# Hybrid RWKV-7 and attention block on eight cores: feed-forward chunks in two pieces, scores normalised on ScalarE, three orders changed

## The diff under test

Four edits, in one diff.

- **Two pieces**: from chunk 3 on, ScalarE rounds each chunk of 4096 columns in two instructions of 2048, each with its own signal, and VectorE subtracts in two. TensorE waits for the first piece at the head of the chunk and for the second in its middle (k=4 of 8 for gate and up; the third of four k, in the first half, for down). Chunks 0 to 2 and the last one stay whole.
- **Own keys ahead of the lanes**: at t=0 VectorE's `drained(0)` stands before `lanes(2, 0)`, no longer behind it.
- **Scores on ScalarE**: VectorE makes the inverse sums only (`inverse_sums`), and earlier in t=5. ScalarE multiplies head by head: heads 0 to 2 ahead of the low half of `us`, heads 3 to 7 behind its high half. `weights_across(p)` waits for 2p+2 heads.
- **Two orders**: at t=5 VectorE does `lanes(7, 0)` before `corner_mask(1, 6)`. At t=6 TensorE does `corners(1, 7)` behind slot 0, no longer before it.

```diff
+        WHOLE = 3
+        def parts_of(f):
+            a = columns(f) // PIECE
+            return [slice(0, a)] if f < WHOLE else [slice(q, q + 1) for q in range(a)]
+
+        def parts_before(f):
+            return sum(len(parts_of(g)) for g in range(f))
...
         def chunk_high(act, f):
...
-            a = n // PIECE
-            act.activation(high_pieces(f)[:, 0:a, :], fraw[i][:, 0:a, :], ACT.Copy).then_inc(s_fhi, 1)
+            for q in parts_of(f):
+                act.activation(high_pieces(f)[:, q, :], fraw[i][:, q, :], ACT.Copy).then_inc(s_fhi, 1)
 
         def chunk_low(eng, f, signal):
...
-            eng.wait_ge(s_fhi, f + 1)
-            eng.tensor_tensor(flo[i][:, 0:a, c], fraw[i][:, 0:a, c], high_pieces(f)[:, 0:a, c].bitcast(F32), ALU.subtract
-                              ).then_inc(signal, 1)
+            for j, q in enumerate(parts_of(f)):
+                eng.wait_ge(s_fhi, parts_before(f) + j + 1)
+                eng.tensor_tensor(flo[i][:, q, c], fraw[i][:, q, c], high_pieces(f)[:, q, c].bitcast(F32), ALU.subtract
+                                  ).then_inc(signal, 1)
...
-        SCORED = 4
+        SCORED, AHEAD = 4, (5,)
+        EARLY = (1, 2, 3, 4, 5)
...
             def weights_across(p):
-                pe.wait_ge(s_pn, 1)
+                pe.wait_ge(s_pn, 2 * p + 2)
...
                 if not last:
                     bs = keys_into_state(t)
-                    if t:
+                    if t in EARLY:
                         corners(pe, 1, nxt, 3)
...
                 fill(t, 0)
+                if 0 < t < LAST and t not in EARLY:
+                    corners(pe, 1, nxt, 3)
...
+            def normalised(*hs):
+                act.wait_ge(s_rcp, 1)
+                for h in hs:
+                    act.activation(sc[:, h, :], sc[:, h, :], ACT.Copy, scale=st8[:, 6, h:h + 1]).then_inc(s_pn, 1)
...
                 if t == SCORED + 1:
                     exps(6, 7)
+                    normalised(0, 1, 2)
...
                 if t == SCORED + 1:
+                    normalised(3, 4, 5, 6, 7)
                     weights(0)
...
-            def normalised():
+            def inverse_sums():
                 dve.wait_ge(s_exp, H + 1)
                 order(dve.tensor_tensor(st8[:, 6, :], st8[:, 5, :], st8[:, 4, :], ALU.add))
                 dve.reciprocal(st8[:, 6, :], st8[:, 6, :]).then_inc(s_rcp, 1)
-                dve.wait_ge(s_rcp, 1)
-                dve.tensor_tensor(sc[:, :, :], sc[:, :, :], st8[:, 6, :].unsqueeze(2).to_broadcast([P, H, BAND]), ALU.mult
-                                  ).then_inc(s_pn, 1)
...
+                if t + 2 < NT and t in AHEAD:
+                    lanes(dve, t + 2, 0)
                 if not last:
                     corner_mask(dve, 1, nxt)
+                if t == SCORED + 1:
+                    inverse_sums()
                 if attend:
                     scores(0)
-                if t + 2 < NT:
+                if t == 0:
+                    drained(mine[0])
+                if t + 2 < NT and t not in AHEAD:
                     lanes(dve, t + 2, 0)
-                drained(mine[0])
+                if t:
+                    drained(mine[0])
...
-                if t == SCORED + 1:
-                    normalised()
-                    corner_mask(dve, 2, nxt)
...
-                if not last and t != SCORED + 1:
+                if not last:
                     corner_mask(dve, 2, nxt)
...
-            def ready(f):
-                pe.wait_ge(s_flo, f if f else 1)
-                if f:
-                    pe.wait_ge(s_flop, 1)
+            def ready(f, q):
+                if q < len(parts_of(f)):
+                    pe.wait_ge(s_flo, parts_before(f) + q if f else 1)
+                    if f:
+                        pe.wait_ge(s_flop, 1)
 
             def gate_up(f):
-                ready(f)
                 b = B.claim(pe, ("gu", f), 2 + f % 3)
                 for k in range(KD):
+                    if k % (KD // 2) == 0:
+                        ready(f, k // (KD // 2))
...
                 for n, k in enumerate(DOWN[m]):
+                    if half == 0 and n % 2 == 0:
+                        ready(f, n // 2)
...
-                ready(NGU + m)
                 mm = down(m, 0)
```

More of the change, by code:

```diff
@@ L944, in chunk_high @@
                 B.result(act, ("out", 1))
-            a = n // PIECE
-            act.activation(high_pieces(f)[:, 0:a, :], fraw[i][:, 0:a, :], ACT.Copy).then_inc(s_fhi, 1)
+            for q in parts_of(f):
+                act.activation(high_pieces(f)[:, q, :], fraw[i][:, q, :], ACT.Copy).then_inc(s_fhi, 1)
         def chunk_low(eng, f, signal):
             i, n = f % len(RAW), columns(f)
-            a, c = n // PIECE, slice(0, PIECE)
-            eng.wait_ge(s_fhi, f + 1)
-            eng.tensor_tensor(flo[i][:, 0:a, c], fraw[i][:, 0:a, c], high_pieces(f)[:, 0:a, c].bitcast(F32), ALU.subtract
-                              ).then_inc(signal, 1)
+            c = slice(0, PIECE)
+            for j, q in enumerate(parts_of(f)):
+                eng.wait_ge(s_fhi, parts_before(f) + j + 1)
+                eng.tensor_tensor(flo[i][:, q, c], fraw[i][:, q, c], high_pieces(f)[:, q, c].bitcast(F32), ALU.subtract
+                                  ).then_inc(signal, 1)
         s_inv16t, s_img2t = sem("inverse_rows_made"), sem("inverse_rows_landed")
```

## What the kernel has to compute

```
h = rmsnorm(x);  proj = h @ w_in
  RWKV-7 group: 8 heads x 64, a state of 64x64 per head carried over the tokens
     S = S*w_t + sa*(kk_t*a_t) + v_t*k_t          o_t = S r_t
  attention group: 8 query heads, 2 key heads, chunks of 64, each sees its own and the chunk before
     m = max(scores, sink)
     probs = exp(scores - m) / (sum(exp(scores - m)) + exp(sink - m))
x = x + concat(o_rwkv, o_attn) @ w_out
gate, up = rmsnorm(x) @ w_gate_up;   x = x + (silu(gate)*up) @ w_down       (inner width 2816)
out = rmsnorm(x)
```

## Where the time went without the edit

| what | value |
|---|---|
| device time, runs shown | 446.9 and 481.1 us, median 464.0 us |
| device time of the profiled execution | 447.76 us |
| span of its slowest core (core 4); of all eight | 445.8 us; 439.5 to 445.8 us |
| TensorE (PE) busy | 414.3 us, 93% of the span, 3974 matmuls |
| VectorE (DVE) busy | 298.9 us, 67% |
| ScalarE (ACT) busy | 223.3 us, 50% |
| GpSimd (POOL) busy | 50.2 us, 11% |
| DMA | 69.77 MB, mean 156 GB/s; 326 to 346 GB/s in most slices from 345 to 423 us |

### Its profile

The page is one execution under the profiler, slowest core; times in us unless marked ns, Lnnn a source line. Parts: engine busy times, 40 slices in busy tenths (PEclk is TensorE's granted clock), DMA queues, the critical chain, the costliest instruction groups (busy, mean ns, idle before and its releaser), DMA issues.

```text
span 445.8 us, 9526 instructions; the slowest of 8 cores (439.5 to 445.8 us)
## 1 busy us (share of the span) xinstructions
PE 414.3 (93%) x3974; PEld 339.1 (76%) x3974; DVE 298.9 (67%) x472; ACT 223.3 (50%) x359; POOL 50.2 (11%) x38
## 2 busy tenths in 40 slices
PE   0999999999898998999999999899999999999993
PEld 0777867777786887999999988788654788887772
DVE  0895843285989775475779696836046699888772
ACT  2973355485632482223344425341265976766531
POOL 2240000052742100000100000000007200000000
PEclk9999999999999999799999999999999999999998
DMA  8953010101036367454552526298990499999901
GB/s 199 319 199 94 0 49 1 47 1 47 0 89 158 63 158 216 98 184 85 159 111 64 103 54 179 86 247 307 325 386 15 140 343 331 337 329 346 340 3 48
DMA packets 62922, 69.77 MB, mean 156 GB/s; under 512 B 43552, under 2 KB 52896, under 8 KB 58912
## 3 DMA queue, kind: packets, MB, share of 16 engines
q1 hardware_dynamic: 62880, 69.16, 50.6%
HBM read 62.23 MB, written 6.82 MB: 155 GB/s over the span
## 4 chain that ended last, share of the span: by engine, by line
PE 67%; DVE 11%; DMA 9%; ACT 7%; issue 4%; SPq 1%; POOL 1%; POOLq 0%; DVEq 0%; ACTq 0%
PE bank L326 13%; PE bank L1828 13%; PE bank L1156 7%; PE bank L1141 5%; PE bank L993 4%; DMA f_raw<-in_w_down 4%; DMA w_raw<-in_w_in 3%; PE bank L1303 2%; PE bank L1203 2%; PE bank L1209 2%; PE bank L336 2%; PE bank L1368 2%; PE bank L341 2%; ACT f_hi L946 2%; PE bank L1346 2%
## 5 line engine op out<-in xcount | busy, mean ns | idle before, releaser
L326 PE MATMUL bank<-hhi,w_hi 128*128 128x512 f32 x144 | 63.8, 443 | 14.0 <-DVE hlo L731 12.3
L953 DVE TENSOR_TENSOR f_lo<-f_raw,f_hi 128x4096 fp32r<-128x4096 f32 (+1 forms) x16 | 68.5, 4289 | 11.8 <-ACT f_hi L946 11.8
L946 ACT ACTIVATE f_hi<-f_raw 128x4096 fp32r<-128x4096 f32 (+1 forms) x17 | 59.8, 3528 | 13.9 <-DMA f_raw<-in_w_down 10.7
L326 PE MATMUL bank<-hhi,w_lo 128*128 128x512 f32 x144 | 57.0, 396 | 0.0
L326 PE MATMUL bank<-hlo,w_hi 128*128 128x512 f32 x144 | 57.0, 396 | 0.0
L326 PEld LDWEIGHTS bank<-hhi,w_hi 128*128 128x128 f32 x144 | 27.7, 192 | 21.2 <-DVE hlo L731 12.7
L1828 PE MATMUL bank<-f_hi,h2hi 128*128 128x512 f32 x88 | 35.3, 401 | 0.4 <-DVE h2lo L1961 0.3
L1828 PE MATMUL bank<-f_hi,h2lo 128*128 128x512 f32 x88 | 34.4, 391 | 0.0
L1828 PE MATMUL bank<-f_lo,h2hi 128*128 128x512 f32 x88 | 34.3, 390 | 0.0
L326 PEld LDWEIGHTS bank<-hlo,w_hi 128*128 128x128 f32 x144 | 27.8, 193 | 6.0 <-issue 1.9
L326 PEld LDWEIGHTS bank<-hhi,w_lo 128*128 128x128 f32 x144 | 27.5, 191 | 6.1
(11 more groups left out here) (245 smaller groups left out, 856.9 us busy)
## 6 DMA issues: line engine op xcount, KB each, us to landing
f_raw<-in_w_gu SPq DMA_DIRECT2D x11, 2048.0 KB, 12.6
f_raw<-in_w_down SPq DMA_DIRECT2D x5, 2048.0 KB, 15.5
w_own<-in_w_in SPq DMA_DIRECT2D x11, 512.0 KB, 6.9
w_raw<-in_w_in SPq DMA_DIRECT2D x9, 512.0 KB, 5.5
xin<-in_x_t SPq DMA_DIRECT2D x8, 512.0 KB, 12.2
n_scratch<-NB SPq DMA_DIRECT2D x8, 512.0 KB, 4.1
wo<-in_w_out SPq DMA_DIRECT2D x2, 2048.0 KB, 13.7
X<-inv_scratch SPq DMA_DIRECT2D x16, 128.0 KB, 3.8
```

The source lines that it names most:

```text
L326: mm = pe.matmul(o, w[s][:, k, :], x[:, q, k, :], start=k == 0 and n == 0, stop=k == KD - 1 and n == 2)
L946: act.activation(high_pieces(f)[:, 0:a, :], fraw[i][:, 0:a, :], ACT.Copy).then_inc(s_fhi, 1)
L953: eng.tensor_tensor(flo[i][:, 0:a, c], fraw[i][:, 0:a, c], high_pieces(f)[:, 0:a, c].bitcast(F32), ALU.subtract).then_inc(signal, 1)
```

## Forecast, written ahead of the run

TensorE standing still on the slowest core bounds it. Core 4: 445.8 - 4.9 - 1.98 - 1.49 = 437.4; core 3: 444.5 - 1.87 = 442.6, plus 2.0 outside: 444.6, or 443; taken 443.5 us, range 441.5 to 446 (0.54).

## Measured

The edit saved 0.91% of the run time.

The changed kernel takes 444.68 us (median of 18 runs, 441.84 to 490.59), the kernel before, run beside it, 449.04 us (17 runs, 446.06 to 481.1). The ratio of the two is 0.9909, with a 95% interval of 0.9878 to 0.994: 0.9% faster, clear of no change by this interval, but less than the 2% that the prediction takes as what a measurement of this kernel tells. The profiled execution took 444.15 us.

A forecast was written before the change was run, and what follows sets the result against it.

The forecast's parts named there:

- The main point: Middle of t=5: the slowest core is one with an "issue" wait there and a lower clock behind it.
- The core list: Whole kernel: the slowest of eight cores sets the end, core 4 with 445.8 us, core 3 following with 444.5.
- The sum for core 4: Core 4's span: 445.8 less 4.9 (t=0), 1.98 (t=5) and 1.49 (chunk heads), giving 437.4 us.
- Own keys at t=0: Second own tile at t=0: the 1.91 us wait and 3.0 us of clock loss go, 4.9 us; bounds 1.9 and 5.2.
- The clock stays at 1.0 until t=5: Sign of being right: TensorE's clock does not fall before t=5, with no wait at t=0's second own tile.
- Scores on ScalarE: First transpose at t=5: the wait for VectorE's multiplication goes, 1.98 us; bounds 0 and 1.98.
- Rival B: Gates at t=6: the program wait moves there as TensorE arrives sooner; 442.7, or 445 to 449 us; chance 0.14.
- Lanes ahead of the mask: VectorE at t=5: lanes moved into 2.73 us of idle time, so ScalarE's three copies just fit.
- Corners at t=6: TensorE at t=6: the same matmuls and transposes change places, 0 us, with 0.6 as bound on either side.
- Two pieces: Late chunk heads in stage 3: waits up to 3.9 us go, 1.49 us in core 4, 1.87 in core 3.
- Rival A: Middle of t=5: program blocks come in time, no core waits; about 439.5 us, or 438; chance 0.24.
- Rival C: Mid-chunk in stage 3: the 13 new waits are not free; slower, 449.7 or over 456 us; chance 0.08.

The follow-up runs named there:

- pieces_alone: The kernel before with the two pieces alone, none of the other three edits: 446.67 us (13 runs), ratio 0.9938 (0.9906 to 0.997).

## Looking back

### Why the prediction held, and where it did not

443.5 us was predicted; 444.15 was the profiled execution, 444.68 the median, inside the range. The main point held in the profiled execution: the slowest core is one that waits for its program in the middle of t=5, with the lower clock behind it. That most of core 4's gain would not be seen did not hold: its span fell by 4.8 us, and that of the slowest core by 3.4 (445.8 to 442.4). By steps:

- **The core list.** I read core 3 as the next behind core 4. Core 0, with 445.6 us in the table, stood between them; the sum leaves it out, and it is the one that ended last.
- **The sum for core 4** (445.8 to 437.4) missed: 441.0. Its three terms were 4.9, 1.98 and 1.49; measured are 1.6, 0.8 and 2.4 (the table, before rounding).
- **Own keys at t=0.** The wait went, as forecast. The 3.0 us of clock did not, on this core: `X` came 2.34 us late and the clock fell behind that. I had named the lanes as the next to be late, and it was the diagonals, for which cores wait 0.5 to 0.9 us in the trace of before too. "The clock stays at 1.0 until t=5" was wrong on this core. The wait for `X` is not of this edit's making: `pieces_alone`, without it, has one of 2.27 us. On core 0, which had the same wait at t=0 in before (1.68 us) and no late `X` in the changed kernel, t=5 starts 3.5 us earlier, where the same sum gives 3.2 (1.68, and 46% of 3.4 us of lower clock): there the term came about. What the forecast also had not is a program wait at t=0. Core 1 of the changed kernel shows one, two cores of the run with the loads moved have 1.36 us, and the trace of before has none of over 0.45 us there:

```profile
175.77 0.73 PE L1381 MATMUL bank<-rs,XT 64*64 64x64 f32 x9 [1.08 <-issue]
```

  The time shows nothing of this edit (0.9922 without, 0.9909 with).
- **Scores on ScalarE.** Right at its place: the three copies took 1.15 us for the 1.1 worked out, the five 1.84 for 1.9, and the three fit ahead of the low `us`, which still waits 0.37 us for TensorE:

```profile
272.31 1.15 ACT L1579 ACTIVATE scores<-scores,st 128x192 f32<-128x192 f32 x3 [0.87 <-DVE st L1727]
273.82 0.59 ACT L1621 ACTIVATE us<-bank 64x512 f32<-64x512 f32 x1 [0.37 <-PE bank L1359]
...
282.89 1.84 ACT L1579 ACTIVATE scores<-scores,st 128x192 f32<-128x192 f32 x5
```

  The term of 1.98 us was too large, since I held the program wait for a fact of three cores. Two more waited in this execution, and on five the gates or the block behind them took a part; in core 4 this is 0.80 us at the gates and 1.06 at the next block. Rival B, to which I gave 0.14, had the place right, beside the forecast and not instead of it. Its reason, that TensorE gets to the gates sooner, is not borne out: the waits stayed with the multiplication back on VectorE. Its 442.7 us is also a span, without the 2.0 us outside, and half of 6.9 is 3.45, not 3.3; as a time it would be 444.8.
- **Lanes ahead of the mask.** That the copies needed them was wrong; the idle time changes its place.
- **Corners at t=6.** 0 in the stretch, as forecast; whether the order brings waits at the gates is open.
- **Two pieces.** The right mechanism, too small a term. Forecast 1.49 in core 4 and 1.87 in core 3, measured 2.4 and 3.0. I had added up the idle times of the rows; each wait costs 0.16 us more than its row says, 0.5 for the three of core 4. With the matmuls of core 4 set against each other in order, start by start, before and after, the whole 2.4 us lie at four chunk heads: 1.04, 0.33, 0.80 and 0.16 us. The last one has no idle time in its row, and behind two of the others the second matmul comes another 0.1 us late. That mid-chunk waits cost nothing by themselves held: the last stretch is 104.5 to 104.6 us on all cores with the pieces alone, and from chunk 11 on seven cores of the changed kernel show no idle time of over 0.3 us at heads or middles. The eighth is core 0, at the middle of chunk 15:

```profile
428.11 0.50 PE L1849 MATMUL bank<-f_hi,hThi 128*128 128x512 f32 x1 [0.54 <-DVE f_lo L963]
```

  That is a wait for late data: ScalarE begins this chunk at 421.61 us on core 0 and at 420.25 on core 4, each time when its load has landed, with the output stage begun at 328.95 and 329.13.
- **The core that ended last.** Core 3 was to end at 442.6 and ended at 441.0: 1.2 us by the larger term of the pieces, and 0.4 in the middle, where its program wait was 2.01 us and not 2.99. Core 0 ended last, at 442.4, with a program wait of 2.28 us that it had not had before. But core 3's stretch from t=5 to t=7 was longer still (62.5 against 61.3); what sets core 0 behind it is the last stretch, 105.9 us against 104.5, by the late chunk 15.
- **Rival A** (no core waits, 439.5 us) did not happen, but the runs say what it needs. By the Trainium skill (Runtime: NRT & Kernel Launch, section Instruction fetch mechanics) crossing into the next 16 KiB block of program is mostly hidden; that agrees with the runs that have no load in flight at t=5, without one such wait there on eight cores, and not with 2 MB in flight, where a core waits up to 2.28 us, in the pieces alone 3.51. **Rival C** found no support.

So the time owes something to luck: two errors of opposite sign (the pieces gave about 1 us more than forecast, and more cores waited for their program, at more places), and a last core that the sum had left out.

### What to carry to other kernels

Before a wait is priced, look for what else the engine would wait for at that place: of two waits beside each other, taking one away can show little. Here the same edits shortened the middle stretch by 2.0 us where the program wait was gone and by about 1 where it was not. A wait for "issue" beside one packet of the instruction queue was here a late block of the program; look for the large load that was started a few us before, and move the load, but never ahead of small transfers on the same queue that somebody waits for. Where matmuls overlap, read the cost of a wait from start to start, not from the idle time.

### What the runs showed of the hardware that I had not expected

- One 2 MB load in flight makes TensorE's next block of program land 4.0 us later (7.2 against 3.2 us behind the start of t=5); 4 MB make it 4.9 us. The matmul starts 1.2 to 1.5 us after the landing.
- On the second chip the clock in stage 3 was granted at 0.81 between 352 and 410 us of core 0, with TensorE busy in 57.46 of 58.00 us; in the trace of the changed kernel it was 1.00 at the same work. With the loads in place the last stretch is 113.3 and 113.6 us in the mean there, 104.8 here; that is twice what all four edits move.
- Every issue wait of over 0.55 us behind stage 1, 111 in 14 traces, stands at one of six places in TensorE's list that lie multiples of 256 instructions apart, to within 2.
- Between two cores of one execution the same wait at the same instruction lies anywhere from 0 to 2.28 us. What decides between them was not settled.
